# A hybrid decoder layer on one core: each expert matrix loaded as one transfer of 16 KB a partition, four of them ahead of cross attention

## The edit

A group is now one whole matrix of one expert (2 MB). Every place of the ring is one run of 16 KB a partition, so that a later load is a single transfer of 2 MB with 16 KB in one run, in HBM and in SBUF. PE goes through all of the first expert's matrix and then the second's, where it took turns between them before. Some buffers of cross attention and of the router move, so that four groups have their places free ahead of cross attention; the others of the first ten come in halves, in a new order.

```diff
-        homes = ((("zs", 0), ("zs", 8)), (("gates", 0), ("gates", 8)), (("u", 0), ("raw", 24)), (("xdt", 0), ("xdt", 8)),
-                 (("raw", 32), ("hi", 16)), (("raw", 0), ("raw", 8)), (("raw", 16), ("bc", 0)), (("q", 0), ("x", 0)),
-                 (("ys", 0), ("work", 8)))
...
+        homes = (("zs", 0), ("xdt", 0), ("gates", 0), ("ys", 0), ("raw", 16), ("raw", 0), ("raw", 32), ("bc", 0), ("x", 0))
+        moe_slot = [place(f"moe{s}", [P, 4096], region, skip=kb * KB) for s, (region, kb) in enumerate(homes)]
...
-        kxT = flat_xdt[:, 0:2048].rearrange("p (k t) -> p k t", k=KT)
-        vx = memn
+        kxT = place("kxT", [P, KT, SEQ], "misc")
+        vx = place("vx", [P, NT, D], "misc", skip=8 * KB)
...
-        qxT = flat_ys[:, 0:2048].rearrange("p (k t) -> p k t", k=KT)
-        xn2 = xn1
-        tT = qxT
+        qxT = place("qxT", [P, KT, SEQ], "u")
+        xn2 = place("xn2", [P, NT, D], "work", skip=8 * KB)
+        tT = flat_work[:, 0:2048].rearrange("p (k t) -> p k t", k=KT)
...
-            def load_part(s, a, e, w, h):
-
+            def load_rows(s, e, off, part, parts_n):
+
+                w = (w_e_gate, w_e_up, w_e_down)[off // 2]
                 t = HID * D // P // w.shape[3]
+                rows = slice(t // parts_n * part, t // parts_n * part + t // parts_n)
                 src = w[0:1, bass.ds(e, 1), :, :].rearrange("o e (p t) n -> p (o e t) n", p=P)
-                src = src[:, t // 2 * h:t // 2 * h + t // 2, :]
-                sp.dma_start(moe_slot[s][a][:, :].rearrange("p (t n) -> p t n", t=t // 2), src)\
-                    .then_inc(moe_landed[s][a], 16)
...
+                sp.dma_start(moe_slot[s][:, :].rearrange("p (t n) -> p t n", t=t)[:, rows, :], src[:, rows, :])\
+                    .then_inc(moe_landed[s], 16)
...
                 if name == "mo00":
-                    first_load(0, 0)
-                    first_load(0, 1)
+                    first_whole(0)
+                    sp.wait_ge(tr_ready, 8)
+                    first_whole(2)
                 if name == "vx00":
                     sp.wait_ge(mix_ready, 8)
-                    first_load(2, 0)
-                    first_load(2, 1)
+                    first_whole(3)
                 if name == "xo00":
-                    first_load(3, 0)
+                    sp.wait_ge(tr_ready, 12)
+                    first_whole(4)
...
-            over_ring(3, 1, raw_slot=3)
-            sp.wait_ge(xo_ready, X_HEADS)
-            first_load(4, 0)
-            first_load(4, 1)
-            over_ring(5, 0, raw_slot=4)
-            over_ring(5, 1, hi_slot=2)
+            over_ring(5, 1, raw_slot=3)
+            sp.wait_ge(xs_ready, NT * X_HEADS)
+            first_load(9, 1)
+            over_ring(7, 0, raw_slot=4)
             over_ring(6, 0, raw_slot=0)
+            over_ring(1, 1, hi_slot=2)
             over_ring(6, 1, raw_slot=1)
-            over_ring(7, 0, raw_slot=2)
-            first_load(7, 1)
-            first_load(8, 0)
-            first_load(9, 1)
-            over_ring(1, 0, hi_slot=0)
-            over_ring(1, 1, hi_slot=1)
-            sp.wait_ge(rl_ready, 2)
-            first_load(9, 0)
+            over_ring(7, 1, hi_slot=0)
+            over_ring(1, 0, hi_slot=1)
+            over_ring(5, 0, raw_slot=2)
+            first_whole(8)
             sp.wait_ge(residual_in, 1)
             sp.wait_ge(xn_lo_done, NT)
-            first_load(8, 1)
+            first_load(9, 0)
             for g in range(MOE_RING + 1, MOE_GROUPS):
                 sp.wait_ge(group_used, 1 if g == MOE_RING + 1 else g - MOE_RING + 1)
-                for a in range(2):
-                    load_part(turn_of(g) % MOE_RING, a, 2 * (g // 6) + a, *load_of(g % 6))
+                load_rows(turn_of(g) % MOE_RING, 2 * (g // 6) + g % 2, g % 6, 0, 1)
...
             def first_layer(ps, where, off, o, rows_at=None):
 
-                for h in range(2):
-                    s, landed_at = where(off + h)
-                    for a in range(2):
-                        pe.wait_ge(moe_landed[s][a], landed_at)
-                    for k in range(KT // 2 * h, KT // 2 * h + KT // 2):
-                        if rows_at is not None and k in rows_at:
+                for a in range(2):
+                    s, landed_at = where(off + a)
+                    pe.wait_ge(moe_landed[s], landed_at)
+                    w = moe_slot[s][:, :].rearrange("p (t n) -> p t n", t=KT)
+                    for k in range(KT):
+                        if a == 0 and rows_at is not None and k in rows_at:
                             pe.wait_ge(m_xg, rows_at[k])
-                        for a in range(2):
-                            w = moe_slot[s][a][:, :].rearrange("p (t n) -> p t n", t=KT // 2)
-                            last = mm(ps[64 * a:64 * a + 64, :], xg[:, k, P * o + CAP * a:P * o + CAP * a + CAP],
-                                      w[:, k % (KT // 2), :], start=(k == 0), stop=(k == KT - 1))
+                        last = mm(ps[64 * a:64 * a + 64, :], xg[:, k, P * o + CAP * a:P * o + CAP * a + CAP],
+                                  w[:, k, :], start=(k == 0), stop=(k == KT - 1))
                     last.then_inc(group_used, 1)
```

More of the change, by code:

```diff
@@ L104, in hybrid_block @@
         u_hi = place("u_hi", [P, KT, SEQ], "u", F32R)
-        outb = place("outb", [P, NT, D], "ys")
-        homes = ((("zs", 0), ("zs", 8)), (("gates", 0), ("gates", 8)), (("u", 0), ("raw", 24)), (("xdt", 0), ("xdt", 8)),
-                 (("raw", 32), ("hi", 16)), (("raw", 0), ("raw", 8)), (("raw", 16), ("bc", 0)), (("q", 0), ("x", 0)),
-                 (("ys", 0), ("work", 8)))
[L112 to L115, removed]
+        outb = place("outb", [P, NT, D], "misc")
+        homes = (("zs", 0), ("xdt", 0), ("gates", 0), ("ys", 0), ("raw", 16), ("raw", 0), ("raw", 32), ("bc", 0), ("x", 0))
+        moe_slot = [place(f"moe{s}", [P, 4096], region, skip=kb * KB) for s, (region, kb) in enumerate(homes)]
+        moe_buf = place("moe_buf", [P, 4096], "hi", skip=8 * KB)
+        moe_slot.append(moe_buf)
         qiT = place("qiT", [P, 4, SEQ], "misc")
@@ L186, in hybrid_block @@
         bias3 = pos_all[:, 0, 0:96].rearrange("p (k h) -> p k h", k=3)
-        xg = place("xg", [P, KT, 4 * CAP], "ys", skip=8 * KB)
-        y_pair_hi = place("y_pair_hi", [P, 2, 512], "hi", F32R)
-        y_pair_lo = place("y_pair_lo", [P, 2, 512], "hi", F32R, skip=4 * KB)
+        xg = place("xg", [P, KT, 4 * CAP], "work", skip=8 * KB)
+        y_pair_hi = place("y_pair_hi", [P, 2, 512], "hi", F32R, skip=8 * KB)
+        y_pair_lo = place("y_pair_lo", [P, 2, 512], "hi", F32R, skip=12 * KB)
         hs = moe_buf[:, 2048:2560]
@@ L198, in hybrid_block @@
         gain_f = flat_work[:, 1024:2048]
-        junk = place("junk", [P, 4, 512], "misc")
+        junk = place("junk", [P, 4, 512], "misc", skip=8 * KB)
         rt = flat_work[:, 4096:4608]
@@ L207, in hybrid_block @@
         landed = [sem(f"landed{s}") for s in range(RING)]
-        moe_landed = [[sem(f"moe_landed{s}_{a}") for a in range(2)] for s in range(MOE_RING + 1)]
+        moe_landed = [sem(f"moe_landed{s}") for s in range(MOE_RING + 1)]
         hi_done = sem("hi_done")
@@ L276, in hybrid_block, with first_parts @@
         FIRST_ROWS = (4, 2, 3, 5)
+        WHOLE = (0, 1, 2, 3, 7)
         def turn_of(g):
             return g if g == 0 else g - 1
+        def first_parts(s):
+            return 1 if s in WHOLE else 2
         def ring_place(pair, off):
@@ L285, in ring_place @@
             if g == 1:
-                return MOE_RING, 16
-            return turn_of(g) % MOE_RING, 16 * (turn_of(g) // MOE_RING + 1)
+                return MOE_RING, 32
+            s = turn_of(g) % MOE_RING
+            return s, 16 * (turn_of(g) // MOE_RING + first_parts(s))
         def loop_place(j, o, off):
@@ L294, in loop_place @@
             each = [m for m in range(12) if (turn_of(LOOPED) + m) % MOE_RING == s]
-            return s, 16 * (past + each.index(6 * o + off) + 1) + 16 * len(each) * j
+            return s, 16 * (past + each.index(6 * o + off) + first_parts(s)) + 16 * len(each) * j
         steps = (["k", "ki", "tm"] + [f"qi{b}" for b in range(4)] + [f"bc{b}" for b in range(8)]
@@ L392, in _, with first_load, first_whole @@
         def _(sp):
-            def load_part(s, a, e, w, h):
+            def load_rows(s, e, off, part, parts_n):
+                w = (w_e_gate, w_e_up, w_e_down)[off // 2]
                 t = HID * D // P // w.shape[3]
+                rows = slice(t // parts_n * part, t // parts_n * part + t // parts_n)
                 src = w[0:1, bass.ds(e, 1), :, :].rearrange("o e (p t) n -> p (o e t) n", p=P)
-                src = src[:, t // 2 * h:t // 2 * h + t // 2, :]
-                sp.dma_start(moe_slot[s][a][:, :].rearrange("p (t n) -> p t n", t=t // 2), src)\
-                    .then_inc(moe_landed[s][a], 16)
[L401 to L406, removed]
```

(20 more changed lines are left out.)

## What the kernel has to compute

```python
u = rms_norm(x, norm_mix); proj = u @ w_in                    # 1024 -> 8936
y_ssm = ssm_branch(...) @ w_ssm_out                           # 32 heads, chunked scan
y_att = dsa_branch(...) @ w_att_out                           # top-k sparse attention
x = x + (sigmoid(g_ssm) * y_ssm + sigmoid(g_att) * y_att) @ w_mix_out
x = x + cross_attention(rms_norm(x, norm_x), rms_norm(mem, norm_mem), w_xq, w_xkv, w_xo)   # 4 heads, 256 memory tokens

# hierarchical_moe on t = rms_norm(x, norm_moe): best of 4 groups, then 2 of its 8 experts
comb = ...                                                    # (256, 32): a token's weight for each expert
for e in range(32):
    hid = silu(t @ w_e_gate[e]) * (t @ w_e_up[e])             # 1024 -> 512
    out = out + comb[:, e:e+1] * (hid @ w_e_down[e])          # 512 -> 1024
x = x + out
out = rms_norm(x, norm_final)
```

## The kernel as it stood

| | |
|---|---|
| time, median of 3 | 980.94 us (980.0 to 981.26) |
| the profiled execution | 981.3 us, its span 979.5 us |
| PE busy | 912.0 us (93%) |
| L1959, gate and up matmuls | 226.6 us busy, 14.6 us idle before them, waiting for weights |
| L1990, down matmuls | 114.1 us busy |
| DMA rate, slices 24 to 39 of 40 | 420 to 422 GB/s |
| granted TensorE clock, mean | 0.991 of full speed |
| one 1 MB load of expert weights | 26.1 to 26.5 us from issue to landing |

### Its profile

One profiled execution on the slowest core, in us unless ns is written; L12 is line 12 of the kernel. 1 busy time (PEld: TensorE's weight loads), 2 busy tenths in 40 slices (PEclk: granted clock), 3 DMA queues, 4 the chain that ended last, 5 costly groups with the idle time before them and its releaser, 6 DMA issues.

```text
span 979.5 us, 13805 instructions
## 1 busy us (share of the span) xinstructions
PE 912.0 (93%) x5695; PEld 629.8 (64%) x5695; DVE 451.7 (46%) x821; ACT 310.8 (32%) x503; POOL 118.6 (12%) x115
## 2 busy tenths in 40 slices
PE   5999899998998999999899999999999989998896
PEld 5899888897888999779774343434343333433432
DVE  5788996767986764364535121212121111211212
ACT  4555446657667434444431000000000000000112
POOL 1000026946880000000000000000000000000000
PEclk9999899999999999999999999999999999999999
DMA  8655444444336767747279999999999999999994
GB/s 208 212 172 173 122 137 129 130 130 126 117 102 181 221 190 271 247 147 250 100 269 391 402 421 421 421 422 421 421 422 421 422 421 422 422 422 421 420 422 187
DMA packets 110649, 278.01 MB, mean 284 GB/s; under 512 B 14899, under 2 KB 78435, under 8 KB 86011
## 3 DMA queue, kind: packets, MB, share of 16 engines
q1 hardware_dynamic: 110442, 276.61, 75.0%
q10 hardware_dynamic: 144, 0.52, 0.1%
HBM read 276.06 MB, written 1.05 MB: 283 GB/s over the span
## 4 chain that ended last, share of the span: by engine, by line
PE 63%; DMA 12%; DVE 10%; ACT 4%; SPq 4%; issue 3%; POOL 3%; ACTq 0%; DVEq 0%; POOLq 0%
PE bank L1959 14%; DMA moe<-in_w_e_up_dram 11%; PE bank L1536 9%; PE bank L1538 9%; PE bank L1537 9%; PE bank L1990 9%; SPq L398 4%; DVE lo_w L943 3%; PE bank L1926 3%; PE bank L1976 2%; ACT hi_w L612 2%; POOL work L586 2%; DVE work L1107 1%; PE bank L1715 1%; PE bank L1624 1%
## 5 line engine op out<-in xcount | busy, mean ns | idle before, releaser
L1959 PE MATMUL bank<-moe,xg 128*64 128x512 f32 x1008 | 226.6, 599 | 14.6 <-DMA moe<-in_w_e_up_dram 10.3
L943 DVE TENSOR_TENSOR lo_w<-raw_w,hi_w 128x2048 fp32r<-128x2048 f32 x68 | 157.1, 2313 | 64.1 <-ACT hi_w L612 63.9
L1536 PE MATMUL bank<-u_hi,hi_w 128*128 128x256 f32 x616 | 178.3, 289 | 0.0
L1538 PE MATMUL bank<-u_hi,lo_w 128*128 128x256 f32 x616 | 175.0, 284 | 0.0
L1959 PEld LDWEIGHTS bank<-moe,xg 128*64 128x64 f32 x1008 | 74.0, 138 | 149.9 <-issue 149.1
L1537 PE MATMUL bank<-u_lo,hi_w 128*128 128x256 f32 x552 | 157.0, 284 | 0.0
L612 ACT ACTIVATE hi_w<-raw_w 128x2048 fp32r<-128x2048 f32 x68 | 128.6, 1891 | 32.7 <-PE bank L1538 29.5
L1536 PEld LDWEIGHTS bank<-u_hi,hi_w 128*128 128x128 f32 x616 | 118.9, 193 | 3.6 <-issue 3.3
L1990 PE MATMUL bank<-moe,moe_buf 128*64 128x512 f32 x512 | 114.1, 596 | 5.8 <-DVE xg L1460 4.7
L1538 PEld LDWEIGHTS bank<-u_hi,lo_w 128*128 128x128 f32 x616 | 118.9, 193 | 0.0
L899 ACT ACTIVATE y_pair_hi<-bank 128x512 fp32r<-128x512 f32 x32 | 19.1, 597 | 300.2 <-PE bank L1990 300.2
(11 more groups left out here) (322 smaller groups left out, 1395.3 us busy)
## 6 DMA issues: line engine op xcount, KB each, us to landing
moe<-in_w_e_up_dram SPq DMA_DIRECT2D x64, 1024.0 KB, 26.1
moe<-in_w_e_down_dram SPq DMA_DIRECT2D x64, 1024.0 KB, 26.5
moe<-in_w_e_gate_dram SPq DMA_DIRECT2D x62, 1024.0 KB, 26.3
raw_w<-in_w_in_dram SPq DMA_DIRECT2D x34, 1024.0 KB, 5.6
raw_w<-in_w_ssm_out_dram SPq DMA_DIRECT2D x8, 1024.0 KB, 5.9
raw_w<-in_w_xkv_dram SPq DMA_DIRECT2D x8, 1024.0 KB, 5.9
raw_w<-in_w_att_out_dram SPq DMA_DIRECT2D x4, 1024.0 KB, 5.0
raw_w<-in_w_mix_out_dram SPq DMA_DIRECT2D x4, 1024.0 KB, 5.3
```

The source lines that it names most:

```text
L943: tt(lo_w[:, m % RING, 0:w], raw_w[:, m % RING, 0:w], hi_w[:, m % HI_RING, 0:w].bitcast(F32), ALU.subtract).then_inc(lo_done, 1)
L1536: mm(dst, left[0], right[0], start=first, stop=False)
L1538: return mm(dst, left[1], right[0], start=False, stop=last)
L1959: last = mm(ps[64 * a:64 * a + 64, :], xg[:, k, P * o + CAP * a:P * o + CAP * a + CAP], w[:, k % (KT // 2), :], start=(k == 0), stop=(k == ...
```

## Expected

The prediction took the DMA stream of 192 MB of expert weights to set the end, with PE having only a few per cent to spare. 979.5 + 2 - 6 + 3, less a few for PE starving less, gave 975 us, range 962 to 1,010.

## On the chip

Change in run time: +21.0%.

The changed kernel takes 1186.09 us (median of 4 runs, 1185.82 to 1187.43) against 980.88 us: slower by 21%, ratio 1.2097 with a 95% interval of 1.2082 to 1.2112. Its profiled execution took 1185.82 us, with a span of 1184.1 us.

The account below looks back on a forecast made before the run.

Parts of the forecast that it names:

- PE would look 32 records ahead: Expert layers: PE must run both experts' array halves at once though the program gives all of one expert first.
- a look 8 records ahead: Rows of L1715 and L1716: four matmuls of L1715 began before any of L1716, taken as showing PE can overlap experts.
- this rival: Expert layers: PE doesn't look far enough, 32 matmuls take up to 13.7 us, ending near 1,280 us; slower overall 0.35.
- The packets: Expert weight stream: 16 KB packets and half as many closing packets save about 1.5%, or 6 us of 400.
- The loads ahead: Loading four groups ahead: gain capped by the 20 MB ring; stream some 2 us behind at 565 us.
- The tail: After the last load: 3 us more, 16 matmuls on one array half in 6.8 us instead of 3.67 us.
- These three parts: Later stream, larger packets and longer end: 979.5 + 2 - 6 + 3, a little under 979 us.
- The few us more: After cross attention: less starving of PE may bring a few us more, so the forecast was 975 us.

## Afterwards

### Why the prediction was wrong

**The main cause.** The prediction gave 975 us (962 to 1,010) and the kernel took 1186.09 us, because PE no longer runs the two experts of a pair side by side for most of a layer. Each expert fills one half of the array's columns. Taking turns at every k, a layer of 32 matmuls (16 of each expert, two for each float32 product) took 7.04 us; with all 16 of one expert ahead of the other's it takes 12.29 us, at the same clock (granted share 1.00 against 0.99) and with the same 592 ns for nearly every single matmul. The page shows PE busy for 1132.4 us instead of 912.0, 220.4 us more. Before, PE had lost 14.6 us to waits for weights, and those are gone; 220.4 - 14.6 = 205.8 us, against 204.6 us that the span grew (979.5 to 1184.1 us). With the turns alone put back the changed kernel took 980.47 us, and with the order alone changed the kernel before took 1186.92 us.

**The step that failed: that PE would look 32 records ahead.** The prediction needed PE to start the second expert's matmuls beside the first's although all of the first's stand before them, and took it as shown by rows of an earlier stage. The mechanism behind it was right: PE does start a matmul of the other half ahead of earlier ones in the program. But the rows that were read are not of experts: they are two heads of the state-space branch, each with two records of 256 columns (L1715) and then two of 128 (L1716). There the second head's first matmul passed three waiting ones. The prediction called this a look 8 records ahead and took it as proof for 32, where a matmul must pass fifteen; the rows said nothing of passing more than three. In the trace after, the second expert's first matmul starts exactly beside the first expert's 13th of 16, with three waiting behind it. So 12 + 4 + 12 = 28 steps of 0.429 us make 12.0 us, where full overlap has 16. The limit was then tested: with turns of four matmuls the kernel took 980.42 us and a layer 7.14 us; with turns of eight, 20 steps make 8.6 us by the same rule, the layer took 8.90 us and the kernel 1028.63 us. The same rows could have told this before the run: three passed is what was seen, so three was the safe reading.

**The size of the loss that was named.** The prediction named this rival and put it at up to 318 us, near 1,280 us, from fully serial matmuls (13.7 us a layer). The measured layer is 12.2 us, because four of each 16 still overlap. An up layer cost 5.2 us more (12.22 against 7.02 us in the chains). A down layer and the gate layer after it cost 8.7 us more together (595.53 to 618.23 us after, 571.62 to 585.58 us before), since they also overlap at their border. For 16 pairs that is about 16 x 13.9 = 223 us, near the 220.4 us that the page has. The range, which ended at 1,010 us, did not hold it, although the chance of slower was put at 0.35.

**The packets: right in size.** 16 KB packets were put at 609 ns instead of two of 309, and 6 us in all. With turns put back, the rate rises from 419 to 421 GB/s to 427, and the median packet of 16 KB takes 613 ns against two of 313 in the filled stretch. From 32 MB to the last weights the stream took 395.0 us instead of 401.3: 6.3 us less.

**The loads ahead: right.** With turns put back more landed early (10 MB by 480.3 us instead of 500.2), and it was worth nothing, because ring and extra place hold 20 MB either way and the next load waits for the first group to be used up. The stream was 1.6 us behind at 32 MB (566.2 against 564.6 us); 2 us had been forecast.

**The tail: right in size, by another route.** The forecast was 3 us more after the last load, because the last matrix would use one half of the array alone. With turns put back both matrices are awaited first and the last down layer runs whole for 7.21 us after the last has landed, against 3.67 us: 3.5 us.

**What was left of the gain.** These three parts added up to about 978.5 us in the prediction, and with turns put back the span is 978.2 instead of 979.5 us. The few us more that were put on less waiting for weights, which made 975 of it, did not come: PE's waits before the gate and up matmuls fell from 14.6 to 9.3 us, but the transfers still set the end. The time ratio is 1.0001 (0.9991 to 1.0011): even with the order right, no change rather than the forecast gain of 6 us.

### What to carry to other kernels

Two matmul streams in different column halves of the array overlap only if the next matmul of the other half stands within a few of the program. Here, with 512-column matmuls, it may pass three waiting ones, so turns of four records (two float32 products) kept the full overlap and turns of eight cost 27% of a layer (8.90 against 7.02 us in the chains). When a change of layout reorders a loop over array halves, keep the turns and wait for both operands first. And when a row shows that an engine looks some way ahead, take from it the distance that it shows and no more.

### What the runs showed of the hardware

- A matmul of one column half starts ahead of matmuls of the other half that stand before it in the program and still wait, if no more than three of them do. The limit showed at borders of 512-column matmuls: the other half began beside the 13th of 16 in the changed kernel, and with turns of eight beside the last four of every turn. Three were also passed where two heads' 256- and 128-column products stand in sequence (225.22 us), but there were no more than three to pass. Whether the limit counts matmuls, the weight loads with them (each matmul here has one of its own), columns or time wasn't tried.
- The Trainium skill ("TensorE: Matmul & The Clock Gate", "The mechanism") says that matmuls start and end strictly in program order. This case's traces differ: four of L1715, two of which stand behind two of L1716 in the program, all start before any of L1716 (225.22 and 225.71 us), and with turns of two k a layer takes 7.14 us, which a strict order would not allow, since the three records behind each turn's first would hold the other half back.
- The Trainium skill ("TensorE: Matmul & The Clock Gate", "Architectural detail: the array is 16× 32×32, not 1× 128×128") gives TensorE a queue of 64 with a partial reorder window for weight loads. That weight loads run under matmuls this case's page agrees with (700.6 us of loads and 1132.4 us of matmuls in a span of 1184.1 us); a depth of 64 no run here shows. For the matmuls of two column halves the runs show a reach of three waiting matmuls, not of a whole layer of 32.
